# Transposes of a block in one go, another order of evictions, and earlier gathers in a mixture-of-experts kernel

## The diff under test

All sixteen transposes of a block go out at one place, between the down products of chunks 8 and 9; the third group gets columns 320 to 479 of the first two banks of `mm`, and the transposes wait for the sums that read these banks. ScalarE and VectorE take the three groups together in step 8 instead of two in step 8 and one in step 9. ScalarE evicts the second half of y (`y_take(b, 1)`) ahead of the next block's first `halves`. The token list moves from after chunk 2 to after chunk 1, `indices` from step 4 to step 3, and the gathers are issued one behind each of the GpSimd products 1 and 2 instead of both behind product 1. GpSimd's product 0 and `take_list` move from the end of the block before to the start of the block, and the stores of x2 into acc_rows are counted on the semaphore of the scatters.

```diff
--- before.py
+++ after.py
@@ -1040,6 +1040,9 @@
         dn = [ps(f"dn{i}", [P, HALF]) for i in range(2)]
         xt = [ps(f"xt{i}", [P, HALF]) for i in range(2)]
         LIST = 480
+        x_cols = [xt[0][:, 0:3 * SLOTS].rearrange("p (k t) -> p k t", k=3),
+                  xt[1][:, 0:3 * SLOTS].rearrange("p (k t) -> p k t", k=3),
+                  mm[:, 0:2, 2 * SLOTS:3 * SLOTS]]
         lists = xt[1][:, LIST:LIST + 16].rearrange("p (s n) -> p s n", s=2)
         x2, gT = k["x2"], y_main[0:E_, :]
 
@@ -1050,8 +1053,8 @@
         slot_ok, rank_ok, hot_ok, list_full, token_ok, idx_ok, cur_ok, rows_in = (
             sem(n) for n in ("slot_ok", "rank_ok", "hot_ok", "list_full", "token_ok", "idx_ok", "cur_ok", "rows_in"))
         xt_full, x_hi_ok, x_lo_ok = sem("xt_full"), sem("x_hi_ok"), sem("x_lo_ok")
-        b_gu_ok, gt_full, gt_ok, bias_full, x2_ok, acc_in = (
-            sem(n) for n in ("b_gu_ok", "gt_full", "gt_ok", "bias_full3", "x2_ok", "acc_in"))
+        b_gu_ok, gt_full, gt_ok, bias_full, x2_ok = (
+            sem(n) for n in ("b_gu_ok", "gt_full", "gt_ok", "bias_full3", "x2_ok"))
         ext_read, y_ok, y_out, y_free = (sem(n) for n in ("ext_read", "y_ok", "y_out", "y_free"))
         pool_turn, mm_clear = sem("pool_turn2"), sem("mm_clear")
         AHEAD = SPLIT - 1
@@ -1064,7 +1067,7 @@
         MM_AHEAD = SPLIT * MC
         SUM_AHEAD = 2
         EXT_AHEAD = 2
-        ACC_STORES = TT + 2
+        OUT_AHEAD = 16 * (TT + 2)
 
         def last_block(eng):
             return eng.value_load(k["last_block"][0:1, 0:1], min_val=E_ - 1, max_val=MAX_BLOCKS - 1)
@@ -1117,12 +1120,11 @@
                                             k["block_first"][:, bass.ds(b, 1)].to_broadcast([P, TT]),
                                             ALU.add).then_inc(rank_ok, 1)
 
-                def gather(turn):
+                def gather(turn, s):
                     until(idx_ok, turn)
-                    for s, n in enumerate(SEG):
-                        nc.gpsimd.indirect_dma_start(
-                            out=rows[s][:], out_offset=None, in_=h_rows,
-                            in_offset=bass.IndirectOffsetOnAxis(ap=idx_next[0:n, s:s + 1], axis=0)).then_inc(rows_in, 16)
+                    nc.gpsimd.indirect_dma_start(
+                        out=rows[s][:], out_offset=None, in_=h_rows,
+                        in_offset=bass.IndirectOffsetOnAxis(ap=idx_next[0:SEG[s], s:s + 1], axis=0)).then_inc(rows_in, 16)
 
                 def bias_gu(e):
                     nc.gpsimd.tensor_copy(b_gu[:], k["bias_gu"][:, :, bass.ds(e, 1)].rearrange("p m a -> p (m a)")).then_inc(b_gu_ok, 1)
@@ -1142,20 +1144,19 @@
                 iota(neg_slot[:], [[-1, SLOTS]], 0, 0)
                 iota(slot_id[:, 0:1], [[0, 1]], T, 1)
                 iota(slot_id[:, 1:2], [[0, 1]], T + P, 1).then_inc(slot_ok, 1)
-                pool.sem_inc(y_free, 1)
                 e = expert_of(0)
                 columns(e, 0)
                 bias_gu(e)
-                gather(1)
+                gather(1, 0)
+                gather(1, 1)
                 columns(expert_of(1), 1)
-                take_list()
                 for t in range(TT):
                     until(x2_ok, 2 * t + 2)
-                    pool.dma_start(acc_rows[t * P:(t + 1) * P, :], x2[:, t, :]).then_inc(acc_in, 16)
+                    pool.dma_start(acc_rows[t * P:(t + 1) * P, :], x2[:, t, :]).then_inc(y_out, 16)
                 for a in range(T, ROWS, P):
                     n = min(P, ROWS - a)
-                    pool.dma_start(acc_rows[a:a + n, :], x2[0:n, 0, :]).then_inc(acc_in, 16)
-                until(acc_in, 16 * ACC_STORES)
+                    pool.dma_start(acc_rows[a:a + n, :], x2[0:n, 0, :]).then_inc(y_out, 16)
+                until(y_out, OUT_AHEAD)
 
                 def product(b, j):
 
@@ -1163,10 +1164,15 @@
                     nc.gpsimd.tensor_tensor(sig[j % 2][:], gate[j % 2][:], sig[j % 2][:], ALU.mult).then_inc(pre_ok, 1)
 
                 def body(b, last):
-                    for j in range(1, PC):
+                    for j in range(PC):
                         product(b, j)
-                        if j == 1 and not last:
-                            gather(b + 2)
+                        if j == 0:
+                            until(y_out, OUT_AHEAD + 32 * b)
+                            pool.sem_inc(y_free, 1)
+                            take_list()
+                        elif j <= len(SEG) and not last:
+                            gather(b + 2, j - 1)
+                        if j == len(SEG) and not last:
                             columns(expert_of(b + 2), b + 2)
                     if not last:
                         until(half_ok, GU_TILES * b + GU_TILES)
@@ -1174,14 +1180,9 @@
                     until(y_ok, 2 * b + 2)
                     for s, buf in enumerate((y_main, y_ext)):
                         scatter(buf, s)
-                    if not last:
-                        product(b + 1, 0)
-                    until(y_out, 32 * b + 32)
-                    pool.sem_inc(y_free, 1)
-                    if not last:
-                        take_list()
-
-                product(0, 0)
+                    if last:
+                        until(y_out, OUT_AHEAD + 32 * b + 32)
+
                 with pool.Fori(0, final) as b:
                     body(b, False)
                 body(final, True)
@@ -1200,7 +1201,7 @@
                 def x_high(turn, g):
                     n, ko = XG[g], sum(XG[:g])
                     act.wait_ge(xt_full, XGS * turn + g + 1)
-                    nc.scalar.activation(x_s[:, ko:ko + n, 0, :], xt[g % 2][:, 0:n * SLOTS].rearrange("p (k t) -> p k t", k=n),
+                    nc.scalar.activation(x_s[:, ko:ko + n, 0, :], x_cols[g],
                                          ACT.Copy).then_inc(x_hi_ok, 1)
 
                 def a_high(b, j):
@@ -1257,16 +1258,14 @@
                             a_high(b, PC - 1)
                         if not last:
                             if c_ == GU:
-                                x_high(b + 1, 0)
-                                x_high(b + 1, 1)
-                            if c_ == GU + 1:
-                                x_high(b + 1, 2)
+                                for g in range(XGS):
+                                    x_high(b + 1, g)
                         if c_ == CHUNKS - 1:
                             y_take(b, 0)
                         if c_ == CHUNKS:
+                            y_take(b, 1)
                             if not last:
                                 halves(b + 1, 0)
-                            y_take(b, 1)
 
                 with act.Fori(0, final) as b:
                     body(b, False)
@@ -1305,7 +1304,7 @@
                 def x_low(turn, g):
                     n, ko = XG[g], sum(XG[:g])
                     dve.wait_ge(x_hi_ok, XGS * turn + g + 1)
-                    nc.vector.tensor_tensor(x_s[:, ko:ko + n, 1, :], xt[g % 2][:, 0:n * SLOTS].rearrange("p (k t) -> p k t", k=n),
+                    nc.vector.tensor_tensor(x_s[:, ko:ko + n, 1, :], x_cols[g],
                                             x_s[:, ko:ko + n, 0, :].bitcast(F32), ALU.subtract).then_inc(x_lo_ok, 1)
 
                 def swiglu(b, j):
@@ -1369,13 +1368,11 @@
                             swiglu(b, PC - 1)
                             a_low(b, PC - 1)
                         if not last:
-                            if c_ == 4:
+                            if c_ == 3:
                                 indices(b + 2)
                             if c_ == GU:
-                                x_low(b + 1, 0)
-                                x_low(b + 1, 1)
-                            if c_ == GU + 1:
-                                x_low(b + 1, 2)
+                                for g in range(XGS):
+                                    x_low(b + 1, g)
                             if c_ == GU + 3:
                                 one_hot(b + 3)
 
@@ -1400,18 +1397,15 @@
                                                k["list_cols"][:, t, :], start=t == 0, stop=t == TT - 1)
                     ins.then_inc(list_full, 1)
 
-                def x_transposes(turn, groups):
-                    if groups[0] == 0:
-                        pe.wait_ge(rows_in, 32 * turn + 32)
-                    else:
-                        pe.wait_ge(x_lo_ok, XGS * turn + 1)
+                def x_transposes(turn):
+                    pe.wait_ge(rows_in, 32 * turn + 32)
+                    pe.wait_ge(sum_ok, GU * turn + SUM_AHEAD - 1)
                     for s, rows_n in enumerate(SEG):
-                        for g in groups:
-                            n, ko = XG[g], sum(XG[:g])
+                        for g, n in enumerate(XG):
                             for i in range(n):
-                                ins = nc.tensor.transpose(xt[g % 2][:, i * SLOTS + s * P:i * SLOTS + s * P + rows_n],
```

(14 more changed lines are left out.)

## The program it belongs to

```python
def expert_block(args):
    xb, e = args
    gu = xb @ w_gate_up[e] + b_gate_up[e]
    gate = jnp.minimum(gu[:, :D_EXPERT], SWIGLU_LIMIT)
    up = jnp.clip(gu[:, D_EXPERT:], -SWIGLU_LIMIT, SWIGLU_LIMIT)
    act = gate * jax.nn.sigmoid(SWIGLU_ALPHA * gate) * (up + 1.0)
    return act @ w_down[e] + b_down[e]

y = lax.map(expert_block, (x_disp, block_expert)).reshape(n_pad, D)
out = jax.ops.segment_sum(y * row_gate[:, None], row_token, num_segments=T)
```

## The kernel as it stood

| | before |
| --- | --- |
| median of 3 runs | 2453.9 us (2450.39 to 2454.22) |
| profiled execution | 2451.07 us, span 2449.4 us |
| granted clock of TensorE, mean | 0.927 |
| PE busy | 2239.6 us (91%) |
| PEld busy | 1915.6 us (78%) |
| DVE busy | 1714.4 us (70%) |
| ACT busy | 1403.9 us (57%) |
| POOL busy | 576.3 us (24%) |

### Profiler output for the unedited kernel

How to read it: one execution, slowest core, us unless ns; L and a number is a source line. 1 busy time by engine, 2 the same in 40 slices (tenths; PEclk the granted TensorE clock), 3 DMA queues, 4 the chain that set the end, 5 groups by cost and what they waited for, 6 DMA issues and landing times. The chain is left out here.

```text
span 2449.4 us, 41754 instructions
## 1 busy us (share of the span) xinstructions
PE 2239.6 (91%) x14022; PEld 1915.6 (78%) x14023; DVE 1714.4 (70%) x2055; ACT 1403.9 (57%) x1840; POOL 576.3 (24%) x599
## 2 busy tenths in 40 slices
PE   7979999889699999999999999999999999999993
PEld 5758777678388888887888888888888888888882
DVE  4236866843576788787777787788787787777882
ACT  5133533421156777666766676677676676666762
POOL 0021211100122233322222333323233322232330
PEclk9977678689599999999999999999999999999997
DMA  4010000040677899788887797988787987777874
GB/s 133 9 35 18 17 0 0 10 164 35 215 240 232 257 287 285 240 257 244 274 248 233 236 285 235 283 273 274 246 276 234 284 279 244 233 239 233 275 218 157
DMA packets 371790, 486.15 MB, mean 198 GB/s; under 512 B 12193, under 2 KB 287137, under 8 KB 371713
## 3 DMA queue, kind: packets, MB, share of 16 engines
q1 hardware_dynamic: 358112, 438.75, 56.0%
q0 software_dynamic: 13632, 46.80, 7.6%
HBM read 450.65 MB, written 34.87 MB: 198 GB/s over the span
## 5 line engine op out<-in xcount | busy, mean ns | idle before, releaser
L1285 DVE TENSOR_TENSOR w_lo<-raw,w_hi 128x2048 fp32r<-128x2048 f32 x384 | 896.4, 2335 | 310.8 <-ACT w_hi L1198 303.5
L1428 PE MATMUL mm<-x_s,w_hi 128*128 128x320 f32 (+1 forms) x4096 | 1020.3, 342 | 34.6 <-ACT y_ext L1227 32.4
L1430 PE MATMUL mm<-x_s,w_lo 128*128 128x160 f32 (+1 forms) x4096 | 940.6, 230 | 0.0
L1198 ACT ACTIVATE w_hi<-raw 128x2048 fp32r<-128x2048 f32 x384 | 733.2, 1910 | 144.9 <-PE mm L1455 84.4
L1428 PEld LDWEIGHTS mm<-x_s,w_hi 128*128 128x128 f32 x4096 | 771.4, 188 | 44.1 <-ACT y_ext L1227 38.3
L1430 PEld LDWEIGHTS mm<-x_s,w_lo 128*128 128x128 f32 x4096 | 783.8, 191 | 1.2
L1218 ACT ACTIVATE half<-mm,b_gu 128x160 f32<-128x160 f32 x512 | 188.6, 388 | 166.2 <-PE mm L1430 164.9
L1136 POOL DMA_INDIRECT acc_rows<-y_main,idx_cur x32 | 52.2, 1632 | 778.9 <-ACT y_main L1229 778.9
L1163 POOL TENSOR_TENSOR sig<-gate,sig 128x320 f32<-128x320 f32 x128 | 197.6, 1550 | 130.1 <-ACT sig L1251 130.1
L1443 PE MATMUL dn<-w_hi,a_s 128*128 128x512 f32 x512 | 217.2, 424 | 0.0
L1444 PE MATMUL dn<-w_hi,a_s 128*128 128x512 f32 x512 | 209.0, 408 | 0.0
(11 more groups left out here) (229 smaller groups left out, 3177.8 us busy)
## 6 DMA issues: line engine op xcount, KB each, us to landing
raw<-in_w_gate_up SPq DMA_DIRECT2D x256, 1024.0 KB, 5.4
raw<-in_w_down SPq DMA_DIRECT2D x128, 1024.0 KB, 5.5
h_rows<-H SPq DMA_DIRECT2D x9, 512.0 KB, 2.6
acc_rows<-x POOLq DMA_DIRECT2D x9, 512.0 KB, 2.9
X<-in_x SPq DMA_DIRECT2D x8, 512.0 KB, 6.6
w_qk<-in_w_in SPq DMA_DIRECT2D x8, 512.0 KB, 4.7
w_raw<-in_w_out SPq DMA_DIRECT2D x8, 512.0 KB, 4.8
x<-in_x SPq DMA_DIRECT2D x8, 512.0 KB, 9.5
```

What stands on the lines that cost most here:

```text
L1198: nc.scalar.activation(w_hi[c_ % SPLIT][:], raw[c_ % RAW][:], ACT.Copy).then_inc(hi_done, 1)
L1285: nc.vector.tensor_tensor(w_lo[c_ % SPLIT][:], raw[c_ % RAW][:], w_hi[c_ % SPLIT][:].bitcast(F32), ALU.subtract).then_inc(lo_done, 1)
L1428: nc.tensor.matmul(dst[:, :, 0:width], hi_[:, ko, m * P:(m + 1) * P], x_s[:, ko, :, 0:width], start=ko == 0, stop=False)
L1430: ins = nc.tensor.matmul(dst[:, 0, 0:width], lo_[:, ko, m * P:(m + 1) * P], x_s[:, ko, 0, 0:width], start=False, stop=ko == KO - 1)
```

## A guess before measuring

TensorE was taken to set the expert loop's pace, busy 1425.58 of 1500.00 us; gains of 38 + 23 + 32 + 11 = 104 us, less 15 us of returning waits, leave 89 us: 2365 us, range 2340 to 2405 us.

## Timing with the edit

New time over old: 0.9578, so faster.

| | after |
| --- | --- |
| median of 4 runs | 2347.73 us (2347.52 to 2351.12), before 2452.14 us in the same comparison |
| ratio to the kernel before | 0.9578 (95% interval 0.9562 to 0.9595), some 104 us less |
| profiled execution | 2347.52 us, span 2345.8 us, granted clock 0.932 |

A forecast was written before the change was run, and what follows sets the result against it.

The forecast's parts named there:

- The stop for x_s: Expert loop, before a block's last four transposes: TensorE's wait for DVE's x_s disappears, 38 us less.
- The clock behind the stop: Down products behind each 2.27 us x_s stop: about six take 0.63 instead of 0.40 us; removing this gives 23 us.
- The stop for y_ext: Before a block's second chunk: ACT evicts y_ext ahead of the next block's half evictions, so 32 us of waiting go.
- The wait for rows: TensorE's wait for gathered rows in the expert loop: token list one chunk earlier brings gathers forward, 11 us less.
- What comes back: Some small waits return in the loop, estimated 15 us, mostly w_hi and w_lo standing behind bunched x evictions.
- The step that missed: Down products, moved up, reach the block's last w_lo at about the time it ends: next to no new wait.
- The rival: Three x_high and x_low together delay w_hi, w_lo; TensorE stops over 2 us per block, clock falls: about 2463 us; slower 0.04.
- the sum ahead of the allowance of 15 us: Expert loop gains for x_s, clock, y_ext and rows: 38 + 23 + 32 + 11 = 104 us, before returning waits.

## Review

### Why the prediction was right

**The outcome and its cause.** The kernel got faster by 104 us, ratio 0.9578 (0.9562 to 0.9595); I had forecast 89 us less, with a range that holds the result. The cause is that TensorE set the pace of the expert loop and three kinds of stops were taken out of it, the largest those for x_s with the lower clock behind them. In the profiled executions the span fell by 103.6 us, and 99.3 us of that lie in the loop: 69.2 us of idle time and 30.0 us of busy time.

**The stop for x_s.** The prediction said that 38.5 us of waiting before the last four transposes would go, with the lower clock behind them. The page before has 40.8 us, none is left, and with the transposes in one go alone the kernel took 0.9732 of the time before, 60 to 72 us less. That is the largest part. The idle time alone would have been 41 us.

**The clock behind the stop.** I took it that every stop is followed by about six products at 0.63 us instead of 0.40 us, 23 us in all. The mechanism holds: in the stretch behind the 2.27 us stop the granted clock was 0.50, the lower of its two levels (1.2 GHz), after an engine that had stood still.

```profile
...
1544.30:1547.00 2.70, 2.70 (x7) 0.50 0.88 297
842.10:844.80 2.70, 2.66 (x13) 1.00 0.65 190
...
```

Each line has a window, its length, PE busy, the granted clock, the DMA share and GB/s. But it is not every stop. The second line is the stretch behind a stop of 2.29 us in another block, at clock 1.00. Of the 17 stops for x_s in the loop 11 were followed by a mean clock below 0.9 over the next 4 us (0.57 to 0.72). Each of these 11 cost 1.7 us, more than the 1.4 us that I took, together 18.8 us instead of 23. After the change the loop loses nothing to the clock. The Trainium skill, page "TensorE: Matmul & The Clock Gate", section "HAM oscillation — how this bites in real kernels", has a kernel whose wait of about 3 to 5 us in every tile sends the clock back to the lower level, so that each tile starts slow. Here it came after shorter stops, of 2.1 to 2.7 us, and after two in three of them; it came after none of the 31 stops of 1.04 us nor the 17 of 0.56 to 0.69 us after the change.

**A term that was missing.** The loop's busy time fell by 30.0 us, and the lower clock explains 18.8 us. The other 11 us are the transposes in one place instead of two, which the prediction counted only for their stop. In the 14 blocks of more than 128 tokens, whose down products met no stop and no lower clock before, TensorE was busy 340.8 us in the down products and transposes before and 335.8 us after; 336.1 us with the transposes in one go alone; and 340.4 us with the last four transposes put behind other products, a change that removes the same stops but keeps two places. The 17 smaller blocks give the other 6 us.

**The stop for y_ext.** Said to give 32 us. It does, and somewhat more: with the y order alone the wait of 32.4 us was gone and the kernel took 0.9843 of the time before, 33 to 45 us less. In the profiled execution 5 us of it are the clock, which fell behind 7 of the 17 stops for x_s and not 11; the other waits did not shrink (that for rows grew by 5.7 us).

**The wait for rows.** Here the sum is right and the reason too simple. I counted 11 us for the gathers, as if the parts added up. They do not. With the list and gather part alone the kernel took 0.9949 (0.9927 to 0.9970), 12.5 us less, though 7.4 of the 11.3 us came back in a longer stop for x_s. With the transposes and the y order but without the list part it took 0.9660: the parts measured alone, 66 and 39 us, add up to 105 us, and together they give 83 us. The faster TensorE reached the transposes 10.1 us after the indices, before the rows were there, the wait for rows doubled to 22.6 us, and five of the 17 stops ahead of the transposes were followed by the lower clock. Moving the token list and the indices one chunk earlier, and nothing of GpSimd's work, took that wait away and brought 0.9590. So the list part is worth some 12 us on its own and some 20 us beside the others. In both, 4 us of it are not the wait for rows at all but lie behind the last product, where the time to the end is 36.3 us instead of 40.3 us; this came with the new order of GpSimd's program, and no step of the prediction had it.

**What comes back.** I allowed 15 us, mostly for high and low parts of the weights (w_hi and w_lo) standing behind x evictions that are bunched together. Waits for w_lo ahead of the down products are 10.1 us and for sums 3.3 us, 13.4 us in all. The amount is about right, the reason is not. The step that missed is where I had w_lo done just as the products reach it: all 17 blocks of at most 128 tokens wait for it, 0.6 us each. The rival, stops of over 2 us for w_lo in every block with the lower clock behind them, did not come: the x evictions stand behind the w_lo that is waited for, and 0.58 us is the typical stop. With both gathers still behind one product it is 18.1 us.

**The size.** 104 us against 89 us: in the loop 7 us of the difference are busy time (30 us against the 23 us of the clock term) and 2 us idle time (69 us against 82 - 15 = 67 us), and 4 us lie behind the loop. That the measured 104 us equal the sum ahead of the allowance of 15 us is chance: the waits did come back, and two gains that the sum did not have made up for them.

### What to carry to other kernels

When one engine is busy for 95% of a stage, its few percent of idle time, listed by name in the view of waits, is the budget, and a stop of TensorE that lets the clock fall is worth more than its length: look at the granted clock behind each kind of stop, and count how many of them show it. Waits that stand in line are not independent: taking one out lengthens the next, and a faster engine arrives early at transfers that had just been in time, so look at how much room the landing of each transfer has left before moving work out of its way. Compare a stage's busy time also in blocks that never stopped: here that told the price of a second interruption from the price of the stop. A stop on a shared buffer can be filled with other work in the engine's own list (here 38 to 54 us, without any new room, against 60 to 72 us with it), which is worth a try before room is found for it.

### What the runs showed of the hardware

The lower clock does not follow from the length of a stop alone. A stop of 2.96 us ahead of the transposes was followed by clock 1.00, one of 2.76 us in the same kernel (transposes and y order) by clock 0.50. With the transposes alone a stop of 1.65 us was followed by clock 1.00 and one of 1.39 us, the shortest in any loop with the lower clock behind it, by 0.69 over 4 us. What else decides it these runs do not show.

A small operation of GpSimd stretched to the end of VectorE's w_lo. The addition on 128x8 elements, POOL in the kernel after and DVE beside it, then POOL in the kernel with transposes and y order:

```profile
...
1382.95 2.27 POOL L1119 TENSOR_TENSOR list_cols<-neg_ranks,block_first 128x8 bf16 x1
...
1382.83 2.32 DVE L1284 TENSOR_TENSOR w_lo<-raw,w_hi 128x2048 fp32r<-128x2048 f32 x1
...
1892.17 0.23 POOL L1119 TENSOR_TENSOR list_cols<-neg_ranks,block_first 128x8 bf16 x1
...
```

It took 2.27 us and ended at 1385.22 us, 0.07 us after the w_lo of 1382.83 to 1385.15 us; with no w_lo beside it, it took 0.23 us. The Trainium skill, page "SBUF — State Buffer", section "SBUF: two separate sides", describes a port pair that GpSimd and VectorE share as an exclusive lock for a whole instruction, which an operation of VectorE with two inputs in SBUF also takes against one of GpSimd that reads SBUF; these rows agree. The addition comes 31 times and took 70.7 us after the change against 7.2 us before. That is half of what GpSimd is busy longer (704.0 against 576.3 us, with the same 599 instructions); for the rest the cause was not looked at. TensorE never waits for GpSimd by name in the loop after the change.
